# A decoder trunk in fp32 on eight cores: own rows of the head in 512-column fp32 tiles, weights in half chunks, one array of 24 slots

## The diff under test

- The u and three q blocks come right after the first v block. They are no longer split: the core's own 96 rows are taken as three groups of 32 tokens, four column groups side by side, each matmul 32 tokens x 512 columns (128 of each of the four blocks) in fp32 from the raw weights. Their eight chunks are loaded as halves, in the order in which the four quarters of the contraction use them.
- The other seven blocks are split in half chunks ("grains"), with three buffers of a half chunk instead of three of a whole one; all tiles of a block take a grain before the next grain comes. Block order behind the own rows: k1, k0, k2, gv, v0, v2.
- The norms of keys and queries are taken for up to four tiles at once. The order on each engine is written out.
- All weight slots lie in one array: 12 in the ring, 3 in place of the split buffers, 9 more (the last 3 of them are used once and then given up).
- The mask of the attention is loaded before the last two grains; ScalarE's tables for silu and sigmoid are called for ahead of their use.
- Scores of two heads are issued alternately, as a pair.
- The last block of the first SwiGLU takes gate and up in one matmul of twice the columns.
- The 31 taps of the convolution: ScalarE makes the products of the second channel group with 31 activations; GpSimd had half of them and VectorE the other half. The mean and the residual matmuls change places.

```diff
-POOL_TAPS = [(2, 0), (2, 1), (3, 0), (3, 1), (1, 1)]
+POOL_TAPS = [(2, 0), (2, 1), (3, 0), (3, 1)]
...
-BLOCKS = [("v", 1), ("v", 2), ("gv", 0), ("u", 0), ("k", 1), ("q", 1), ("k", 2), ("q", 2), ("k", 0), ("q", 0), ("v", 0)]
-FIRST = 2
+
+BLOCKS = [("v", 1), ("u", 0), ("q", 1), ("q", 2), ("q", 0), ("k", 1), ("k", 0), ("k", 2), ("gv", 0), ("v", 0), ("v", 2)]
...
+FIRST = 2 + 2 * OWN_TILES
+SPLIT_BLOCKS = [b for b, (kind, g) in enumerate(BLOCKS) if kind in ("v", "k", "gv")]
+GRAINS = 4 * len(SPLIT_BLOCKS)
+
+
+BANKS = {"v1": (0, 1, 2, 3), "u0": (5,), "q1": (5,), "q2": (5,), "q0": (5,), "k0": (6, 7), "k1": (0, 1, 2, 3), "gv0": (6, 7),
+         "k2": (0, 1, 2, 3), "v0": (6, 7), "v2": (0, 1, 2, 3)}
...
-RING = 8
+RING = 12
 SPLITS = 3
-EXTRA = 8
+EXTRA = 9
...
+AFTER_HEAD = [c % RING for c in range(C_OUT - RING, C_OUT)] + [EXTRA_0, EXTRA_0 + 1, EXTRA_0 + 2, RING, RING + 1, RING + 2,
+                                                              EXTRA_0 + 3, EXTRA_0 + 4, EXTRA_0 + 5, EXTRA_0 + 6, EXTRA_0 + 7,
+                                                              EXTRA_0 + 8]
 
...
+def place(s):
+
+    return RING - 1 - (s - AFTER_HEAD[0]) % RING if s < RING else s
...
+        with ExitStack() as every:
+            slots_all = alloc(every, "slots", [P, SLOTS, CHUNK])
+        alloc(ctx, "ring_place", [P, RING, CHUNK])
+        with ExitStack() as split:
+            w_hi = alloc(split, "w_hi", [P, SPLITS, GRAIN], F32R)
+            w_lo = alloc(split, "w_lo", [P, SPLITS, GRAIN], F32R)
+        alloc(ctx, "split_place", [P, SPLITS, CHUNK])
 
...
+            for i in range(4):
+                for c in range(2 + i // 2, FIRST, 2):
+                    half = slice(i % 2 * GRAIN, (i % 2 + 1) * GRAIN)
+                    load(raw(c)[:, half], w_all[CHUNK_AT[c]:CHUNK_AT[c + 1]].rearrange("(p n) -> p n", n=CHUNK)[:, half],
+                         own_loaded[i])
...
             load(rows[:], rows_d, gmlp_loaded)
             load(sguw[0:Q], sguw_d, gmlp_loaded)
...
+            sp.wait_ge(tr_done, TR_A + 1)
             for j in range(COLS):
                 load(xres[j * G:(j + 1) * G], xres_d.rearrange("(r t) (j c) -> t j r c", r=GROUPS, j=COLS)[:, j], xres_loaded)
-            load(mats[:], mats_d[:, 1:3, :], mats_loaded)
-            for c in range(4, N_CHUNKS):
+            for c in range(C_OUT + RING + 1, N_CHUNKS):
...
+
...
+            copy_k(12)
             act.dma_start(amask, amask_d).then_inc(amask_loaded, 16)
...
+            use_table(2, ACT.Silu)
+            silu(0)
+            silu(1)
+            hidden_turned(0)
+            hidden_turned(1)
+            silu(2)
+            hidden_turned(2)
             squares(1)
+            use_table(3, ACT.Sigmoid)
...
+            act.wait_ge(cT_ready, 1)
+            for d in range(C_TAPS):
+                w = V_CW + C_TAPS + d
+                ins = act.activation(taps_act[:, :, d], cT[:, 1, 2 + d:2 + d + OWN], ACT.Copy, scale=vecs[:, w:w + 1])
+            ins.then_inc(taps_scaled, 1)
             act.wait_ge(cd_done, 3)
...
+            def grain(n):
+
+                b = SPLIT_BLOCKS[n // 4]
+                kind, g = BLOCKS[b]
+                m = rows_of(kind)
+                pe.wait_ge(lo_ready, split_count(n))
+                for t in tiles_in(b):
+                    a = TILES[t][3]
+                    if n % 4 == 0:
+                        for z in free_before(t):
+                            pe.wait_ge(*z)
+                    for e in range(2):
+                        k = 2 * (n % 4) + e
+                        ws = slice(e * W, (e + 1) * W)
+                        last = passes(ps[0:m, bank_of(t), :], of_tokens(xg_hi[:, k, :], kind, g, a), of_tokens(xg_lo[:, k, :], kind, g, a),
+                                      w_hi[:, n % SPLITS, ws], w_lo[:, n % SPLITS, ws], k == 0, k == KD - 1)
+                    if n % 4 == 3:
+                        last.then_inc(proj_done, 1)
+                if n % 4 < 3:
+                    last.then_inc(grain_done, 1)
+
+            def own_quarter(i):
+
+                blocks = [TILES[T_U + e][0] for e in range(OWN_TILES)]
+                z = [raw(2 * b + i // 2) for b in blocks]
+                step = z[1].offset - z[0].offset
+                assert all(y.offset - x.offset == step for x, y in zip(z, z[1:]))
+                pe.wait_ge(own_loaded[i], 16 * OWN_TILES)
+                for k in range(2 * i, 2 * i + 2):
+                    for r in range(GROUPS):
+                        ins = quads(bank_of(T_U) + r, 0, OWN_TILES * P, xq, k, r, lambda j: bass.AP(
+                            z[0].tensor, z[0].offset + k % 4 * W + P * j, [z[0].ap[0], [step, OWN_TILES], [1, P]]),
+                            k == 0, k == KD - 1)
+                if i % 2 == 1:
+                    ins.then_inc(proj_done if i == 3 else chunk_done, OWN_TILES)
+
+            def turn_kq(i):
...
-            def scores(hd):
-                p, r0 = hd // 2, HEAD * (hd % 2)
-                hr = slice(r0, r0 + HEAD)
-                bank = SCORE[hd % 2]
...
+            def score_pair(p):
+
+                if p >= 1:
+                    pe.wait_ge(softmax_in, 2 * p)
+                rows_of_head = [slice(HEAD * e, HEAD * e + HEAD) for e in range(2)]
+                for e, hr in enumerate(rows_of_head):
+                    pe.matmul(ps[:, SCORE[e], 0:N0], qT[hr, 0, p, :], kT0[hr, p, :], start=True, stop=True)
                 for g, kT in ((1, kT1), (2, kT2)):
                     for r in range(CLASSES):
                         sl = slice(SLOT * r, SLOT * r + SLOT)
-                        ins = pe.matmul(ps[sl, bank, N0 + (g - 1) * P:N0 + g * P], qT[hr, g, p, sl],
-                                        kT[hr, p, r * P:(r + 1) * P], start=True, stop=True)
-                ins.then_inc(scores_done, 1)
+                        for e, hr in enumerate(rows_of_head):
+                            ins = pe.matmul(ps[sl, SCORE[e], N0 + (g - 1) * P:N0 + g * P], qT[hr, g, p, sl],
+                                            kT[hr, p, r * P:(r + 1) * P], start=True, stop=True)
+                            if (g, r) == (2, CLASSES - 1):
+                                ins.then_inc(scores_done, 1)
...
+            project_first()
+            pe.wait_ge(xq_ready, 1)
+            own_quarter(0)
+            row_norms()
+            for i in range(1, 4):
+                own_quarter(i)
+            pe.wait_ge(ident_loaded, 16)
+            for n in range(4, 8):
+                grain(n)
+            turn_kq(0)
+            turn_kq(1)
+            grain(8)
+            turn_kq(2)
+            for n in range(9, 12):
+                grain(n)
+            turn_kq(3)
+            grain(12)
+            turn_kq(4)
+            turn_kq(5)
+            grain(13)
+            turn_kq(6)
+            turn_kq(7)
+            grain(14)
+            turn_kq(8)
+            for n in range(15, 21):
+                grain(n)
+            turn_kq(9)
+            turn_kq(10)
+            grain(21)
+            grain(22)
+            turn_kq(11)
+            turn_kq(12)
+            grain(23)
+            grain(24)
+            mix()
+            grain(25)
+            grain(26)
+            pe.wait_ge(gated, 1)
+            turn(TR_A, u, P, None)
+            grain(27)
+
+            def turn_b():
+                turn(TR_B + 1, b_nat[:, 2 * P:4 * P], P, (b_ready, 2))
 
             def wide_row(c, i, k, r, banks, x, first, last):
 
...
+            def gate_and_up0(b, i):
+
+                gate, up = raw(C_F0_GATE[b][i]), raw(C_F0_UP[b][i])
+                pe.wait_ge(*raw_ready(C_F0_GATE[b][i]))
+                pe.wait_ge(*raw_ready(C_F0_UP[b][i]))
+                n = F0_BLOCKS[b] // COLS
+                for r in range(GROUPS):
+                    both = ps[:, F0_BANKS[b][r], :].rearrange("p (e n) -> p e n", e=2)
+                    for k in range(2 * i, 2 * i + 2):
+                        for j in range(COLS):
+                            at = j % 2 * (XW - n)
+                            w = bass.AP(gate.tensor, gate.offset + (k % 2 * COLS + j) * n,
+                                        [gate.ap[0], [up.offset - gate.offset, 2], [1, n]])
+                            ins = pe.matmul(both[G * j:G * (j + 1), :, at:at + n], xT_g[:, k, G * r:G * (r + 1)], w, start=k == 0,
+                                            stop=k == KD - 1, skip_group_check=True)
+                ins.then_inc(pair_used, 1)
...
-            def normalise_kq(t):
-
-                _, kind, g, a = TILES[t]
-                n, i = rows_of(kind), KQ_TILES.index(t)
-                col = stat_col(kind, g, a)
+            def split_lo(n):
+                z, c = raw_grain(n)
+                v.wait_ge(hi_ready, split_count(n))
+                v.tensor_tensor(w_lo[:, n % SPLITS, :], z, w_hi[:, n % SPLITS, :].bitcast(F32), ALU.subtract).then_inc(lo_ready, 1)
...
+            def head_sums(i, at):
+
+                n = width_of(TILES[KQ_TILES[i]][1])
```

(150 more changed lines are left out.)

712 lines of the change are left out of this document (357 added, 355 removed).

## The computation

```python
def mixer_ab(h, w_in, sgu_g, sgu_b, sgu_w, sgu_bias, q_g, k_g, w_out):
    proj = h @ w_in                                   # 1024 x 5632
    a = jax.nn.gelu(proj[..., :2 * A_WIDTH], approximate=False)
    u, v = a[..., :A_WIDTH], a[..., A_WIDTH:]
    a_out = chunked_spatial_gating(u, layer_norm(v, sgu_g, sgu_b), sgu_w, sgu_bias)
    qkv = proj[..., 2 * A_WIDTH:].reshape(bn, s, 3, N_DIL, B_HEADS, B_HEAD_DIM)
    for g in range(N_DIL):                            # windows 128, 512, 2048, dilations 1, 4, 16
        q = apply_rope(rms_norm(qkv[:, :, 0, g], q_g[g]), pos)
        k = apply_rope(rms_norm(qkv[:, :, 1, g], k_g[g]), pos)
        o, l = dilated_group_attention(q, k, qkv[:, :, 2, g], DIL_RATES[g], DIL_WINDOWS[g] // DIL_RATES[g])
    b_out = jnp.sum(softmax(lses)[..., None] * jnp.stack(outs), axis=0)
    return jnp.concatenate([a_out, b_out], axis=-1) @ w_out

def mixer_cd(h, w_in, conv_c_w, conv_c_b, c_ln_g, c_ln_b, conv_d_w, w_out):
    proj = h @ w_in                                   # 1024 x 2560
    c = proj[..., :C_WIDTH] * jax.nn.sigmoid(proj[..., C_WIDTH:2 * C_WIDTH])
    c = causal_depthwise_conv(c, conv_c_w) + conv_c_b     # 31 taps
    c = jax.nn.silu(layer_norm(c, c_ln_g, c_ln_b))
    gate_b, gate_c, hv = jnp.split(proj[..., 2 * C_WIDTH:], 3, axis=-1)
    d = gate_b * causal_depthwise_conv(gate_c * hv, conv_d_w)   # 3 taps
    return jnp.concatenate([c, d], axis=-1) @ w_out

def reference(x, ...):
    for layer in range(2):
        x = x + mixer(rms_norm(x), ...)               # layer 0: mixer_ab, layer 1: mixer_cd
        h = rms_norm(x, ffn_norm_g[layer])
        x = x + (jax.nn.silu(h @ w_gate) * (h @ w_up)) @ w_down     # 1024 x 2816, 2816 x 1024
```

## Where the time went without the edit

| | before |
|---|---|
| median of 3 runs (lowest to highest), us | 422.46 (422.42 to 425.81) |
| span of the profiled execution, us | 422.8 |
| its cores, us | 414.4 to 422.8 |
| TensorE busy | 398.0 us (94%), 4017 matmul instructions |
| VectorE / ScalarE / GpSimd busy | 164.0 / 114.9 / 76.1 us |
| moved by DMA | 116.09 MB, mean 275 GB/s |
| chain that ended last | PE 65%, DVE 20%, DMA 5% |
| DMA share, 0 to 60 us | 0.87, 1.01, 1.00 for each 20 us |
| DMA share, 240 to 400 us | 0.99 to 1.01 for each 20 us, 327 to 350 GB/s |

### One profiled run, no edit

How to read it: one execution, slowest core, us unless ns; L and a number is a source line. 1 busy time by engine, 2 the same in 40 slices (tenths; PEclk the granted TensorE clock), 3 DMA queues, 4 the chain that set the end, 5 groups by cost and what they waited for, 6 DMA issues and landing times.

```text
span 422.8 us, 9085 instructions; the slowest of 8 cores (414.4 to 422.8 us)
## 1 busy us (share of the span) xinstructions
PE 398.0 (94%) x4017; PEld 280.2 (66%) x4017; DVE 164.0 (39%) x384; ACT 114.9 (27%) x175; POOL 76.1 (18%) x89
## 2 busy tenths in 40 slices
PE   8999999999899897989998999889999859999997
PEld 7998996998799675746754566675655647333432
DVE  2667223999976999121221000010021494200000
ACT  3663455416224552243411010101010212101100
POOL 1002000265644666100000000000000582000000
PEclk9996999999899997989999999999999989999999
DMA  7999985822320999999684999999999999999990
GB/s 182 275 257 288 347 291 215 296 102 77 123 72 30 281 329 362 301 342 307 245 299 141 316 345 326 324 348 350 343 340 339 326 334 327 352 347 350 347 370 35
DMA packets 21798, 116.09 MB, mean 275 GB/s; under 512 B 2368, under 2 KB 5664, under 8 KB 10368
## 3 DMA queue, kind: packets, MB, share of 16 engines
q1 hardware_dynamic: 21616, 115.26, 81.9%
q10 hardware_dynamic: 144, 0.26, 0.3%
HBM read 115.25 MB, written 0.26 MB: 273 GB/s over the span
## 4 chain that ended last, share of the span: by engine, by line
PE 65%; DVE 20%; DMA 5%; issue 2%; ACT 2%; SPq 2%; POOL 1%; DVEq 0%; ACTq 0%; POOLq 0%
PE ps L1013 25%; PE ps L1176 15%; DVE w_lo L1340 6%; PE ps L829 6%; PE ps L830 5%; PE ps L831 5%; PE ps L845 4%; DMA ring<-w_all 3%; DMA kn<-amask_d 2%; SPq L490 2%; DVE kn L1355 1%; DVE c_acc L1536 1%; DVE kn L1381 1%; DVE st_m L1348 1%; PE ps L958 1%
## 5 line engine op out<-in xcount | busy, mean ns | idle before, releaser
L829 PE MATMUL ps<-w_hi,xg 128*128 128x512 f32 (+1 forms) x204 | 86.2, 422 | 6.0 <-DVE w_lo L1340 5.9
L830 PE MATMUL ps<-w_hi,xg 128*128 128x512 f32 (+1 forms) x204 | 83.5, 409 | 0.0
L831 PE MATMUL ps<-w_lo,xg 128*128 128x512 f32 (+1 forms) x204 | 83.2, 408 | 0.0
L829 PEld LDWEIGHTS ps<-w_hi,xg 128*128 128x128 f32 (+1 forms) x204 | 52.8, 259 | 12.4 <-issue 7.3
L831 PEld LDWEIGHTS ps<-w_lo,xg 128*128 128x128 f32 (+1 forms) x204 | 52.8, 259 | 5.7
L830 PEld LDWEIGHTS ps<-w_hi,xg 128*128 128x128 f32 (+1 forms) x204 | 53.0, 260 | 5.1
L1340 DVE TENSOR_TENSOR w_lo<-ring,w_hi 128x2048 fp32r<-128x2048 f32 x19 | 43.8, 2315 | 25.3 <-ACT w_hi L626 25.3
L603 POOL TENSOR_TENSOR taps_pool<-cT,vecs 128x992 f32<-128x992 f32 x5 | 13.6, 2739 | 160.3 <-ACT cT L786 159.9
L1013 PE MATMUL ps<-extra,xT_g 128*32 128x256 f32 (+2 forms) x768 | 40.0, 353 | 1.6 <-issue 1.6
L1013 PE MATMUL ps<-ring,xT_g 128*32 128x256 f32 (+2 forms) x704 | 35.3, 343 | 6.6 <-issue 4.0
L626 ACT ACTIVATE w_hi<-ring 128x2048 fp32r<-128x2048 f32 x19 | 36.3, 1911 | 13.2 <-PE ps L831 12.2
(11 more groups left out here) (180 smaller groups left out, 472.7 us busy)
## 6 DMA issues: line engine op xcount, KB each, us to landing
ring<-w_all SPq DMA_DIRECT2D x40, 1024.0 KB, 15.9
extra<-w_all SPq DMA_DIRECT2D x25, 1024.0 KB, 19.2
w_raw<-w_all SPq DMA_DIRECT2D x23, 1024.0 KB, 14.9
ring<-w_all SPq DMA_DIRECT2D x11, 768.0 KB, 17.3
extra<-w_all SPq DMA_DIRECT2D x4, 768.0 KB, 6.5
xT<-xT_d SPq DMA_DIRECT2D x8, 256.0 KB, 7.0
ring<-w_all SPq DMA_DIRECT2D x8, 256.0 KB, 7.4
xg_raw<-w_all SPq DMA_DIRECT2D x2, 1024.0 KB, 8.7
```

The source lines that it names most:

```text
L829: pe.matmul(o, x_hi, hi, start=first, stop=False)
L830: pe.matmul(o, x_lo, hi, start=False, stop=False)
L831: return pe.matmul(o, x_hi, lo, start=False, stop=last)
```

## On the chip

Change in run time: -4.0%.

The changed kernel took 405.29 and 407.5 us in its two undisturbed runs against 422.4 to 425.8 us before: ratio 0.9595, 95% interval 0.9522 to 0.9668. The profiled execution spans 403.5 us on its slowest core (core 2), against 422.8 us (core 3), 19.3 us less.

The account below looks back on a forecast made before the run. TensorE with VectorE's preparation bounds the head, the weight stream what follows; head 10, mask 10.1, paired scores 4, tables and taps 4 sum to 28 us, to 394; 3 given back makes 397 us, 384 to 411 in 8 of 10 cases.

Parts of the forecast that it names:

- The head: From 34.8 us to the wait at 173.5 us: 10 us taken back of some 27 us beyond the matmuls.
- their old matmul price: Own rows in the head: priced as before, 96 matmuls again, four side by side, but in full fp32.
- The slack: In the head's 138.7 us: some 27 us go to transposes, late splits and norms, beside 111 us of matmuls.
- the best cadence: TensorE in the head: 95 matmuls in 20 us, which makes its 528 matmuls 111 us.
- The mask: Behind the head: TensorE stands 10.1 us for the attention mask; loaded earlier, that wait goes.
- Paired scores: Attention: pairing saves about half of 0.62 + 0.57 us for each of eight heads, say 4 us.
- Tables and taps: Behind the head: early ScalarE tables and the shared convolution taps save 4 us together.
- The stream gives back 3 us: Weight stream: it can follow by 20 to 25 us, a little less than TensorE gains, so 3 us are given back.
- the last gap closes: Weight stream, 220 to 240 us, idle 30%: twelve ring slots instead of eight let it run four chunks further, closing this gap.

## Looking back

### Why the prediction held in its sum, and which of its steps missed

The forecast was 397 us, 384 to 411, with 28 us saved on TensorE's path and 3 given back to the weight stream. Measured were 405.3 and 407.5 us, inside the range and above its centre. That it came so near is in part luck: the head missed its term by 13.2 us, and the stretches behind it saved 25.1 us where 18.1 were forecast.

**The main cause of the gain.** TensorE reached the convolutions 21.8 us earlier (310.5 instead of 332.3 us), all of it behind the head. The wait for the attention mask fell from 10.3 to 1.6 us between the head's end and the first softmax, the attention from 27.6 to 22.0 us, and the stretch of the first SwiGLU from 120.9 to 110.2 us. Each was undone alone: with the mask late the convolution input came 10.7 us later, with the scores of one head at a time 5.2 us later, with tables and sums of squares late 10.3 us later (8.9 of them in the stretch itself), and the kernel's span was 14.4, 7.5 and 8.8 us longer. These don't add up to the 19.3 us, because a delay before 220 us also holds back the slots that the weight stream waits for. The stream was the condition: with its lead behind the head cut from 13 chunks to 8, TensorE was as early as ever at the convolutions (310.65 us), yet the kernel took as long as the old one (ratio 0.9994), with 15.1 us of waits for loads in the second SwiGLU.

**The head: forecast 10 us shorter, measured 3.2 us longer.** This step failed. The forecast took the own rows (u and q, 96 rows of the core) at their old matmul price and put the wait for the loads behind them at nothing.

- The order of loads was not priced. The first block and the own rows need 12 MB with the activations, and TensorE was through with them at 54.8 us; the first half chunk of the next block landed at 58.2 us, and the first matmul came at 63.7 us. In the old order the first split blocks keep TensorE busy for each 2 MB about as long as the own rows do for 8 MB (96 x 0.234 = 22.5 us for four tiles, 21.4 us for four quarters of 5.36 us). The profile shows the 9.0 us of waiting, and the slow matmuls behind it, at a granted clock of 0.76 for 60 to 80 us:

```profile
49.40 5.36 PE L1112 MATMUL ps<-slots,cat 128*32 128x512 f32 x48 [1.42 <-DMA slots<-w_all]
63.73 0.79 PE L926 MATMUL ps<-w_hi,xg 128*128 128x512 f32 x1 [8.98 <-ACT v L737]
64.31 0.63 PE L927 MATMUL ps<-w_hi,xg 128*128 128x512 f32 x1
64.74 0.63 PE L928 MATMUL ps<-w_lo,xg 128*128 128x512 f32 x1
```

  They start 0.43 us apart until 69.6 us, which costs 14 x 0.19 = 2.7 us. The level is 1.2 GHz: the Trainium skill, "TensorE: Matmul & The Clock Gate", section "Wait — 56ns, not 53.3ns?", gives 426.7 ns from start to start for 512 columns on a cold array, and the trace's 0.43 us agrees; its 215.7 ns for a warm one does not match the 0.234 us measured for these fp32r matmuls. Wait and slow matmuls together are 11.7 us; without them the head would have been 8.5 us shorter than before (an estimate from these rows), near the 10 of the forecast. When 4 MB of the own rows' load were moved behind the next block (with the second half of the contraction computed from the first half's weights), the wait and the slow matmuls were gone and the head ended 6.1 us earlier, although a slower stream in that run let the own rows end only at 60.2 us.
- Of the 9.0 us, 3.1 are not the load but the order on ScalarE and VectorE: the evacuations of the first block (its copies out of the PSUM banks that the next block needs) stood behind the split that waits for the load. With the evacuations put ahead of it TensorE's first matmul came 2.5 us after the half chunk landed, against 5.6 us in the changed kernel; in that one run the half chunk itself landed 2.9 us later, so the first matmul came at the same time.
- The slack was over-counted, but that did not make the miss. The forecast took 95 instructions in 20 us as the best cadence, 0.211 us each, and found 27 us of waste in 138.7 us. Single matmuls in clean stretches of both kernels start 0.234 us apart, as here in the kernel before:

```profile
41.84 0.40 PE L829 MATMUL ps<-w_hi,xg 128*128 128x512 f32 x1
42.08 0.40 PE L830 MATMUL ps<-w_hi,xg 128*128 128x512 f32 x1
42.31 0.40 PE L831 MATMUL ps<-w_lo,xg 128*128 128x512 f32 x1
```

  The count of 95 held the short transposes too. 528 matmuls at 0.234 us are 123.6 us, which leaves 15 us, transposes included. Of these, 5.9 us were waits for low parts of the weights from VectorE:

```profile
PE ps L829 <- DVE w_lo L1340: 5.9, 3, 3.1
```

  Behind the longer two of them, and behind the row norms at 34.8 us, 32 matmuls started 0.43 us apart, which is 6.1 us more (granted clock 0.85, 0.91 and 0.83 for 20 to 40, 100 to 120 and 160 to 180 us; the last window also holds the wait for the mask). The changed kernel, with cheaper splits (VectorE 34.2 us busy instead of 43.8) and batched norms, has one such wait of 1.0 us behind the hole, and its granted clock is 1.00 from 80 to 180 us. So this part gave most of what there was: the 18 tiles of the other blocks took 113.0 us (63.7 to 176.8 us), 2.7 of them the slow matmuls of above, against 116.2 us before (138.7 less 22.5 for the four own tiles).

The own rows at their old price was right: 21.4 us against 22.5, with 1.9 us of waits for their own loads between the quarters.

**The mask: forecast 10.1 us, measured 8.7.** Right. Undone alone it cost more than itself, 14.4 us, for TensorE's clock (0.74 from 180 to 200 us) and the stream's idle time (11.1 us instead of 1.9) follow from it.

**Paired scores: forecast 4 us, measured 5.6 in the attention**, 4.7 of them undone by issuing single heads.

**Tables and taps: forecast 4 us, measured 8.9 and none.** The term was mis-sized both ways. With tables and sums of squares late, TensorE waits 2.3 us for the first silu and 3.9 us for the transposed convolution input, with a table load of 1.28 us in each chain, and the stretch grows by 8.9 us. The load time is the one of the Trainium skill, "ScalarE: Activation LUTs", section "What ACT_TABLE_LOAD costs" (about 1283 ns), and the trace agrees. What the early call and the early sums save is much more than the load: in both places the chain of the late kernel also holds VectorE's small steps on the sums (218.9 to 221.2 and 314.2 to 316.7 us). The two were not separated. The shared taps gave nothing, and no run undid them alone: the convolution stretch took 19.6 us instead of 19.7. VectorE still reduces all taps, and from the input copy to the biased sums it took 15.0 us instead of 16.3 (325.6 and 348.6 us); the mean then waited 0.7 us behind the transposed gate, which now stands ahead of it, and the way from the mean to the output projection took 3.8 us instead of 3.3:

```profile
319.82 2.21 DVE L1771 TENSOR_REDUCE c_acc<-taps_act 128x64 f32<-128x1984 f32 x1
...
325.15 0.42 DVE L1777 TENSOR_TENSOR c_acc<-c_acc,vecs 128x256 f32<-128x256 f32 x1
326.04 0.20 PEld L937 LDWEIGHTS ps<-ident,sil 128*128 128x128 f32 x2 [0.90 <-ACT sil L895]
...
326.32 1.00 PE L1398 MATMUL ps<-c_acc,mats 128*128 128x64 f32 x8
```

**The stream gives back 3 us: measured 2.6 behind the convolutions.** The sum is about right, but on the profiled core the cause was another: it waited for no load there, and lost the time in the output projection, whose first 56 matmuls took 9.1 us against 6.5, at a granted clock of 0.68 over them instead of 1.00. On the seven other cores that wait for loads it is 0.4 to 3.2 us in total. The forecast that the last gap closes was right (share 0.70 to 1.00 between 220 and 240 us). That TensorE and the stream now arrive together is shown by two runs: lengthening TensorE's path with late tables lengthened the whole with no wait for loads at the end, and holding the stream lengthened it with nothing but such waits.

Not settled: how much of the 19.3 us would remain with the old slots alone (the stream was held further back than in the old kernel), what the merged last block of the first SwiGLU saves (the stretch with late tables and sums is 1.8 us shorter than in the old kernel, in which three gaps of TensorE, 3.2 us in total, have no releaser in the profile), and how much the whole time would gain from the better order on ScalarE and VectorE.

### What to carry to other kernels

Where a stream of weights and a compute engine limit a kernel in turn, price a change on both: a wait of TensorE costs its own length and, where it holds slots back, idle time of the stream on top (14.4 us for a wait of 9.2). When blocks are reordered, write beside each its megabytes and its compute time: eight megabytes that feed 21 us of matmuls behind four that feed another 22 leave TensorE waiting, however cheap they are otherwise. On the other engines, put work that needs no load ahead of work that waits for one: here it stood behind, and cost 3.1 us. And take the cadence of an engine from the starts of single instructions of one kind, not from a count in a window that mixes kinds.

### What the hardware showed that was not expected

- A saturated stream moved 327 to 349 GB/s between 240 and 380 us in both kernels, but over all runs only 179 to 229 GB/s in the first 20 us at a DMA share of 0.84 to 0.88, and 253 to 319 GB/s in the 20 us behind, with spreads from run to run: the first split half chunk behind the own rows landed between 57.1 and 61.1 us in the runs that kept the order of loads. The Trainium skill, "DMA: Bandwidth & Descriptors", section "Specifications", gives about 358 GB/s as the limit of HBM for one core; the saturated stretches lie 3 to 9% under it.
- Scores of two heads on the two halves of the contraction rows, issued in turn, took 0.60 us for 32 recorded matmuls in all pairs but the first (0.71 us), where one head alone had taken 0.57 us for 16.
